# Later landings in the plan of a hybrid attention, retention and MLP block, tiles on both sides of a step's own work, sigmoids moved, last root on ScalarE

## Chip, cores and metric

One Trainium2 chip, all 8 cores, no communication between them: each core computes 128 of the 1,024 tokens (16 of each block of 128) and reads all weights and all tokens itself. The metric is the device time of the slowest core in microseconds (us). ACT is ScalarE, DVE is VectorE, PE is TensorE, SP is the queue that issues the DMAs.

## What is computed

A decoder block in fp32, cut to what matters here:

```
u = RMSNorm(h)                      # h: 16 meta tokens + 1024 tokens, 1024 features
y_da  = 8 heads of differential attention (two softmax maps, ALiBi, causal), normed per head
y_ret = 4 heads of retention (decay instead of softmax), normed per head, * silu(gate_out)
h += W_o(sigmoid(g_a) * (y_da @ W_da) + sigmoid(g_r) * (y_ret @ W_ret))
h += W_down(relu(RMSNorm(h) @ W_up)^2)
out = RMSNorm(h) * final gain       # meta positions dropped
```

## The kernel before

**Tiles.** Weights come as 184 tiles of 128 x 1024 fp32 (512 KB), and the tokens, as values for the sums, as 8 more (`x`). A product in nearly full precision takes three TensorE passes: high by high, high by rest, rest by high. So nearly every tile is first rounded by ACT to its high part (`w_hi`, line 1045, called by `high_part`), then DVE takes the rest (`w_lo`, line 662, `low_part`), and only then does PE use it (lines 674 to 676, `passes`).

**The plan.** `make_plan` writes the order of TensorE's work by hand as 279 steps. In the order of time: keys `K` of the 8 attention heads (quarters q), with the scores `S h 0`, `S h 1` of the head before, its transposed probabilities `T h` and rows of the gates between them; then, for each of 8 feature tiles d, the retention's sums `retU d` and value rows `retV d-1` (two tiles a step pair); attention's sums `daU d` with `daV`; then the projections `wr`, `wd`, the merged branches `mT`, the output projection `wo`, the transposed stream `uT`, and the MLP's `up`, `fT`, `down`. PE raises one semaphore, `pe_step`, after each step. Each engine walks through the same list, and an engine's own work for a step (`run(step)`) waits until PE has ended that step: for `retU d`, ACT rounds the sum (`pur_hi`), DVE takes its rest (`pur_lo`).

**The planner.** `step_ns` gives each step a cost, `BEGIN` sums them. `place_tiles` walks through the tiles in the order of their DMAs. It finds each a cell that is free, counts a transfer (`TRANSFER_NS` 1,620, landed `LATENCY_NS` 2,100 after it), and puts the rounding into a modelled queue of ACT and the rest into one of DVE (class `Queue`, `put`). The queues hold each engine's own work: what it does ahead of a step (`SCALAR_FIRST`, `VECTOR_FIRST`) and after it (`scalar_work`, `vector_work`). `put` answers with a step; the engine does the tile at the begin of that step, ahead of its FIRST work. A tile that the model starts between the FIRST work and the end of a step has no such place: `max(..., self.last + 1, least)` moves it to the begin of the next step, behind the own work of this one.

**In-order queues.** ACT, DVE and SP work strictly in this order. A rounding whose tile has not landed holds up all that is behind it on ACT.

**Special work.** Ahead of `retU 3` ACT turns the gates into sigmoids (two of 128 x 1024) and silu (128 x 2048). Ahead of `retU 1` to `retU 7` ACT rounds the attention's probabilities (`a_hi`, key tile d-1 ahead of `retU d` at first), and DVE takes their rest (`a_lo`). DVE's `S h 1` also makes the rests of the keys of head h+1 (`low_keys`). SP loads the core's own tokens `x_res` behind `wd half 0` (line 620). At the end, after `down half 1`, DVE adds the stream, ACT sums the squares, DVE does mean and inverse root by 12 small instructions (lines 1555, 1300, 1291 to 1297), scales two halves (line 1559), and SP stores them (line 650).

Of the kernel before, what the change touches and what calls it, by code (L numbers as in the profile page):

```python
# [182 lines left out]
TRANSFER_NS, LATENCY_NS = 1620, 2100  # L183
FIRST_TRANSFER_NS, TOKENS_NS = -8700, {("K", 0): 1, ("K", 1): 9}
# [22 lines left out]
def vector_work(s):  # L207

    kind = s[0]
    if kind == "K":  # L210
        return {0: (0, 2000), 3: (0, 1250)}.get(s[2]) if s[1] >= 2 else None
    if kind == "gate":
        return (0, 2000) if s[1:] in ((2, 5), (3, 4)) else None
# [6 lines left out]
    if kind == "S":  # L220
        return 0, 4000 if s[2] and 2 <= s[1] + 1 < DA_HEADS else 1550
# [16 lines left out]
class Queue:  # L238

    def __init__(self, work, first, begin):  # L240
        self.own = []
        for i, s in enumerate(PLAN):
            if s in first:
                self.own.append((BEGIN[i], first[s], i))
            if work(s):
                after, ns = work(s)
                self.own.append((BEGIN[i + 1] + after, ns, i))
        self.now, self.last = begin, -1

    def put(self, earliest, ns, latest, least, most):  # L250

        while True:
            release, own_ns, step = self.own[0] if self.own else (math.inf, 0, len(PLAN))
# [4 lines left out]
            self.now, self.last = waits, step
            self.own.pop(0)
        self.now = start + ns  # L260
        under_way = int(np.searchsorted(BEGIN, start, side="right")) - 1
        return start, max(min(under_way, step, most), self.last + 1, least)


def place_tiles(cells):
# [22 lines left out]
    for tile in STREAM:  # L288
# [21 lines left out]
        least, most = 0, most_of[tile]  # L310
        if tile[0] != "x":
# [5 lines left out]
            least = hi_behind[tile] + 1  # L317
        start, step = scalar.put(wish, SCALAR_NS, due[tile] - 3000, least, most)
        split_at[tile] = step, start
        start, step = vector.put(start + SCALAR_NS + HAND_NS, VECTOR_NS, due[tile] - 1400, step, most)  # L320
        low_at[tile] = step, start
        assert tile[0] == "x" or step <= FIRST_USE[tile], (tile, PLAN[step], start, use, split_at[tile], vector.last)
# [51 lines left out]
    "fin": "half of the result is there", "out": "half of the result is stored",  # L374
# [3 lines left out]
def build(nc, t):  # L378
    ctx = ExitStack()
    with ctx:  # L380
# [73 lines left out]
        cells += [(w_at + 4 * PITCH, ("S", 6, 1), ("retU", 0), "k_lo", DA_HEADS),  # L454
                  (hi_at, ("S", 6, 1), ("retU", 1), "k_lo", DA_HEADS),
# [139 lines left out]
        def _(sp):  # L595
# [26 lines left out]
            def load_gain():  # L622
# [4 lines left out]
                      (("wd half", 0), load_own), (("down", 2 * KT), load_gain)]  # L627
# [1092 lines left out]
```

## Time and profile before

| | |
|---|---|
| median of 3 runs | 593.36 us (589.92 to 605.26) |
| the profiled execution | 590.05 us |
| its slowest core (6) | span 588.2 us |
| its other cores | 580.1 to 587.5 us |
| busy on core 6: PE, DVE, ACT | 543.1, 383.8, 316.1 us |

The rows below are of core 6 unless they name another. Times in the rows are from the span's start. "Busy" PE counts a matmul's whole modelled time, so a slower clock shows as longer matmuls, not as idle time. A line can be a helper's: 1045 is every copy of ACT. The 1.85 us between span and time lie around the program.

### The profile page before, as it was taken

To read this page: it belongs to the slowest core of one execution; us is meant where nothing else is said; L and a number is where in the kernel's file an instruction comes from. 1 tells how busy PE (TensorE), PEld (TensorE's weight loads), DVE (VectorE), ACT (ScalarE), POOL (GpSimd) and SP (SyncE) were. 2 spreads that over 40 slices of the span, in tenths; PEclk is the share of its full clock that TensorE was granted. 3 is DMA by queue.
4 is the path that set the end of the run, shared out by engine and by line. 5 is a ranking of instruction groups with operands and counts; after the bars stand their busy time and mean duration, and the time that the engine had idled before them with its cause. 6 is when DMAs were issued, how large, how long until landed. Compare 5 with 4: busy or idle time off the path is not lost.

```text
span 588.2 us, 7094 instructions; the slowest of 8 cores (580.1 to 588.2 us)
## 1 busy us (share of the span) xinstructions
PE 543.1 (92%) x2716; PEld 453.1 (77%) x2716; DVE 383.8 (65%) x514; ACT 316.1 (54%) x412; POOL 0.2 (0%) x4
## 2 busy tenths in 40 slices
PE   1999899999999999989996999999999869999994
PEld 1987576998789779856785787888888657888883
DVE  3997572565467666769565575624426858999995
ACT  4875462614534653366678356314326647877771
POOL 0000000000000000000000000000000000000000
PEclk9999999999999899978897899999999989999998
DMA  7999655013130131496482435564329999999941
GB/s 223 328 337 327 234 158 162 1 42 138 37 108 21 53 107 47 126 293 180 170 286 72 163 132 183 201 221 160 122 74 304 320 337 313 328 345 328 320 192 37
DMA packets 30530, 110.71 MB, mean 188 GB/s; under 512 B 3520, under 2 KB 3776, under 8 KB 30368
## 3 DMA queue, kind: packets, MB, share of 16 engines
q1 hardware_dynamic: 30496, 110.25, 56.8%
q8 instruction: 22, 0.36, 0.2%
q14 instruction: 12, 0.10, 0.1%
HBM read 109.71 MB, written 0.52 MB: 187 GB/s over the span
## 4 chain that ended last, share of the span: by engine, by line
PE 75%; DVE 8%; DMA 8%; ACT 6%; issue 3%; SPq 0%; DVEq 0%; ACTq 0%
PE psum L674 21%; PE psum L675 20%; PE psum L676 20%; DMA x_res<-in_x_own 3%; PE psum L806 3%; DVE w_lo L662 3%; DMA w_raw<-in_w 3%; PE psum L805 3%; PE psum L714 2%; PE psum L908 2%; DMA xt_raw<-in_xt 2%; PE psum L698 1%; PE psum L812 1%; ACT w_hi L1045 1%; DVE xt_raw L1322 1%
## 5 line engine op out<-in xcount | busy, mean ns | idle before, releaser
L662 DVE TENSOR_TENSOR w_lo<-w_raw,w_hi 128x1024 fp32r<-128x1024 f32 x170 | 199.1, 1220 | 47.7 <-ACT w_hi L1045 47.1
L1045 ACT ACTIVATE w_hi<-w_raw 128x1024 fp32r<-128x1024 f32 x170 | 174.2, 1057 | 71.2 <-DMA w_raw<-in_w 42.0
L674 PE MATMUL psum<-xt_hi,w_hi 128*128 128x348 f32 x192 | 63.6, 331 | 12.1 <-DVE xt_lo L1311 12.1
L675 PE MATMUL psum<-xt_lo,w_hi 128*128 128x348 f32 x192 | 62.6, 326 | 0.0
L676 PE MATMUL psum<-xt_hi,w_lo 128*128 128x348 f32 x192 | 62.6, 326 | 0.0
L674 PEld LDWEIGHTS psum<-xt_hi,w_hi 128*128 128x128 f32 x192 | 36.9, 192 | 13.6 <-issue 13.0
L674 PE MATMUL psum<-w_hi,xo_hi 128*128 128x512 f32 x84 | 37.8, 451 | 2.0 <-DVE w_lo L662 2.0
L1110 ACT ACTIVATE z<-z,few 128x1044 f32<-128x1044 f32 x16 | 18.7, 1166 | 36.1 <-DVE few L1390 35.9
L1385 DVE CUSTOM_DVE_ANT_0 z<-psum,bias 128x1044 f32<-128x1044 f32 x16 | 19.9, 1245 | 27.1 <-PE psum L806 27.1
L675 PEld LDWEIGHTS psum<-xt_lo,w_hi 128*128 128x128 f32 x192 | 36.8, 192 | 0.0
L676 PEld LDWEIGHTS psum<-xt_hi,w_lo 128*128 128x128 f32 x192 | 36.8, 192 | 0.0
L676 PE MATMUL psum<-w_hi,xo_lo 128*128 128x512 f32 x84 | 35.6, 423 | 0.0
L675 PE MATMUL psum<-w_lo,xo_hi 128*128 128x512 f32 x84 | 35.5, 422 | 0.0
L674 PE MATMUL psum<-a_hi,x_hi 128*128 128x512 f32 (+2 forms) x88 | 31.7, 360 | 0.0
L675 PE MATMUL psum<-a_lo,x_hi 128*128 128x512 f32 (+2 forms) x88 | 31.1, 354 | 0.0
L676 PE MATMUL psum<-a_hi,x_lo 128*128 128x512 f32 (+2 forms) x88 | 31.1, 354 | 0.0
L1045 ACT ACTIVATE a_raw<-psum,few 128x96 f32<-128x96 f32 (+3 forms) x40 | 10.3, 350 | 31.8 <-PE psum L812 31.8
L674 PE MATMUL psum<-w_hi,uT_hi 128*128 128x512 f32 x64 | 25.4, 396 | 0.4 <-issue 0.4
L674 PE MATMUL psum<-w_hi,fT_hi 128*128 128x512 f32 x64 | 25.2, 394 | 0.0
L675 PE MATMUL psum<-w_lo,uT_hi 128*128 128x512 f32 x64 | 25.1, 392 | 0.0
L675 PE MATMUL psum<-w_lo,fT_hi 128*128 128x512 f32 x64 | 25.0, 391 | 0.0
L676 PE MATMUL psum<-w_hi,fT_lo 128*128 128x512 f32 x64 | 25.0, 391 | 0.0
(205 smaller groups left out, 1088.6 us busy)
## 6 DMA issues: line engine op xcount, KB each, us to landing
w_raw<-in_w SPq DMA_DIRECT2D x184, 512.0 KB, 13.0
xt_raw<-in_xt SPq DMA_DIRECT2D x8, 522.0 KB, 12.0
x_raw<-in_w SPq DMA_DIRECT2D x8, 512.0 KB, 5.7
decay<-in_decay SPq DMA_DIRECT2D x1, 1504.0 KB, 9.4
bias<-in_dist SPq DMA_DIRECT2D x1, 522.0 KB, 3.4
xo_raw<-in_xo SPq DMA_DIRECT2D x1, 512.0 KB, 16.6
xq<-in_x_own SPq DMA_DIRECT2D x1, 512.0 KB, 17.5
x_res<-in_x_own SPq DMA_DIRECT2D x1, 512.0 KB, 18.5
```

The lines of the kernel that those rows point to most:

```text
L662: return engine.tensor_tensor(lo[:, :], raw[:, 0:lo.shape[-1]], hi[:, :].bitcast(F32), ALU.subtract)
L674: nc.tensor.matmul(out, st_hi, mv_hi, start=first, stop=False)
L675: nc.tensor.matmul(out, st_hi, mv_lo, start=False, stop=False)
L676: return nc.tensor.matmul(out, st_lo, mv_hi, start=False, stop=last)
L698: mm = nc.tensor.matmul(psum[:, OWN_BANKS[half], :], xo_gain[:, k, :], w_raw[tile][:, halves[half]], start=k == 0, stop=k == KT - 1)
L714: mm = nc.tensor.transpose(psum[:, bank, n * P:(n + 1) * P], src, ident[:, :])
L805: nc.tensor.matmul(out, q_hi[:, c, h, :], ks[h % 2][c][:, part], start=True, stop=False)
L806: mm = nc.tensor.matmul(out, q_lo[mine, h, :], ks[h % 2][c][mine, part], start=False, stop=True)
L908: mm = nc.tensor.matmul(psum[:, 4 + h // 4, (h % 4) * P:(h % 4 + 1) * P], pud[d % 2][:, h, :], w_raw[tile][:, h * P:(h + 1) * P], start=d ...
L1045: return nc.scalar.activation(dst, src, func, scale=scale)
L1110: nc.scalar.activation(z[:, c, 0:LQ], z[:, c, 0:LQ], ACT.Exp, bias=nb[:, c:c + 1], scale=DA_SCALE, accum_out=esum[:, c:c + 1]).then_inc(S[ ...
L1385: nc.vector.tensor_tensor_reduce(z[:, c, 0:LQ].rearrange("p (n k) -> p n k", n=3), psum[:, SCORE_BANKS[0]:SCORE_BANKS[0] + 3, 0:PART], bia ...
```

## The change

1. **Later landings:** `LATENCY_NS` goes from 2,100 to 3,600, and `FIRST_TRANSFER_NS` by as much the other way; so only tiles that wait for a cell land later in the model.
2. **Slots:** a step i has two places for tiles, 2i at its begin, and 2i+1 behind its FIRST work and ahead of its own work.
3. **Costs and order:** some costs of DVE in the model are raised by about 0.5 us; `low_keys` moves from `S h 1` to `S h 0`.
4. **Sigmoids** go from `retU 3` to `daU 3`, with a Sqrt of one column behind them that loads its table. Silu stays. DVE waits for them ahead of `ret_m`.
5. **Cells:** two cells open at `gate 2 2` and `gate 2 3` instead of `S 6 1`; `x_res` is loaded behind `ydT 1` instead of `wd half 0`, and its cell closes at `ydT 0`.
6. **End:** DVE puts the last gain on while ACT squares; ACT takes the root, DVE its reciprocal and one Newton step. Then DVE scales 640 columns and ACT 384 in parallel; SP stores the one part, ACT's queue the other.

```diff
-TRANSFER_NS, LATENCY_NS = 1620, 2100
-FIRST_TRANSFER_NS, TOKENS_NS = -8700, {("K", 0): 1, ("K", 1): 9}
+TRANSFER_NS, LATENCY_NS = 1620, 3600
+FIRST_TRANSFER_NS, TOKENS_NS = -10200, {("K", 0): 1, ("K", 1): 9}
@@ vector_work
-        return {0: (0, 2000), 3: (0, 1250)}.get(s[2]) if s[1] >= 2 else None
+        return {0: (100, 2550), 3: (0, 1250)}.get(s[2]) if s[1] >= 2 else None
-        return (0, 2000) if s[1:] in ((2, 5), (3, 4)) else None
+        return (200, 2550) if s[1:] in ((2, 5), (3, 4)) else None
-        return 0, 4000 if s[2] and 2 <= s[1] + 1 < DA_HEADS else 1550
+        return 0, 4050 if s[2] == 0 and 2 <= s[1] + 1 < DA_HEADS else 1550
@@ SCALAR_FIRST
-                ... ("retU", 3): 4500, ...
+                ... ("retU", 3): 3200, ("daU", 3): 5000, ...
@@ Queue
-                self.own.append((BEGIN[i], first[s], i))
+                self.own.append((BEGIN[i], first[s], 2 * i))
-                self.own.append((BEGIN[i + 1] + after, ns, i))
+                self.own.append((BEGIN[i + 1] + after, ns, 2 * i + 1))
-        under_way = int(np.searchsorted(BEGIN, start, side="right")) - 1
-        return start, max(min(under_way, step, most), self.last + 1, least)
+        under_way = 2 * int(np.searchsorted(BEGIN, start, side="right")) - 1
+        return start, max(min(under_way, slot, most), self.last + 1, least)
@@ cells
-        cells += [(w_at + 4 * PITCH, ("S", 6, 1), ("retU", 0), "k_lo", DA_HEADS),
-                  (hi_at, ("S", 6, 1), ("retU", 1), "k_lo", DA_HEADS),
+        cells += [(w_at + 4 * PITCH, ("gate", 2, 2), ("retU", 0), "kf", DA_HEADS),
+                  (hi_at, ("gate", 2, 3), ("retU", 1), "k_lo", DA_HEADS),
@@ sync
-                      (("wd half", 0), load_own), (("down", 2 * KT), load_gain)]
+                      (("ydT", 1), load_own), (("down", 2 * KT), load_gain)]
@@ scalar, down half
+                    if part == 1:
+                        act.wait_ge(S["o_sum_sq"], 2)
+                        act.wait_ge(S["e_part"], 1)
+                        nc.scalar.activation(e_sd[:, 0:1], e_ss[:, 1:2], ACT.Sqrt, bias=e_ms[:, 0:1], scale=1.0 / D)\
+                            .then_inc(S["e_sd"], 1)
+                        act.wait_ge(S["o_gain"], 2)
+                        act.wait_ge(S["e_rs"], 1)
+                        copy(out_st[:, out_parts[1]], out_st[:, out_parts[1]], e_rs[:, 0:1]).then_inc(S["fin_act"], 1)
+                        act.wait_ge(S["fin_act"], 1)
+                        nc.scalar.dma_start(t["out"][:, out_parts[1]], out_st[:, out_parts[1]]).then_inc(S["out"], 16)
@@ scalar, walk (vector's likewise with rests_until and low_at)
-                while tile and split_at[tile][0] == i:
-                    high_part(tile)
-                    tile = next(waiting, None)
+                round_until(2 * i)
...
                 if step == ("retU", 3):
-                    act.wait_ge(S["gate_out"], 8)
+                    copy(gate_out[:, :, :], gate_out[:, :, :], func=ACT.Silu).then_inc(S["sig"], 1)
+                if step == ("daU", 3):
                     for branch in (gate_a, gate_r):
-                        copy(branch[:, :], branch[:, :], func=ACT.Sigmoid)
-                    copy(gate_out[:, :, :], gate_out[:, :, :], func=ACT.Silu).then_inc(S["sig"], 1)
+                        copy(branch[:, :], branch[:, :], func=ACT.Sigmoid).then_inc(S["sig"], 1)
+                    copy(e_sd[:, 1:2], ones[:, 0:1], func=ACT.Sqrt)
...
+                round_until(2 * i + 1)
                 if reads(step):
                     ended(*step)
                     run(step)
@@ vector, down half
-                    link(nc.vector.tensor_tensor(e_ms[:, 0:1], e_ss[:, 0:1], e_ss[:, 1:2], ALU.add))
-                    mean(e_ms[:, 1:2], e_ms[:, 0:1], D)
-                    rsqrt(e_rs[:, 0:1], e_ms[:, 1:2], e_nt[:, 0:1])
-                    for half in range(2):
-                        nc.vector.scalar_tensor_tensor(out_st[:, halves[half]], h_own[:, halves[half]], e_rs[:, 0:1],
+                    nc.vector.tensor_tensor(out_st[:, cols], h_own[:, cols], g_fin[:, cols], ALU.mult)\
+                        .then_inc(S["o_gain"], 1)
...
+                    dve.wait_ge(S["e_sd"], 1)
+                    link(nc.vector.reciprocal(e_rs[:, 0:1], e_sd[:, 0:1]))
+                    link(nc.vector.tensor_tensor(e_nt[:, 0:1], e_rs[:, 0:1], e_rs[:, 0:1], ALU.mult))
+                    link(nc.vector.scalar_tensor_tensor(e_nt[:, 0:1], e_nt[:, 0:1], -0.5, e_ms[:, 1:2], ALU.mult, ALU.mult))
+                    nc.vector.scalar_tensor_tensor(e_rs[:, 0:1], e_nt[:, 0:1], 1.5, e_rs[:, 0:1], ALU.add, ALU.mult)\
+                        .then_inc(S["e_rs"], 1)
...
+                    nc.vector.tensor_scalar(out_st[:, out_parts[0]], out_st[:, out_parts[0]], e_rs[:, 0:1], None,
+                                            ALU.mult).then_inc(S["fin"], 1)
```

## Rows read from the trace of the kernel before

**Rows 1.** All cores: span and mean granted clock of TensorE.
```profile
core 0: 580.5 us, clock 0.982
...
core 6: 588.2 us, clock 0.967
```

**Rows 2.** Windows of 50 and 5 us: busy by engine, granted clock, DMA share, GB/s.
```profile
250.00:300.00 50.00, 46.36 (x181) 34.24 (x180) 34.32 (x53) 32.88 (x50) 0.00 (x0) 0.83 0.70 220
300.00:350.00 50.00, 42.43 (x207) 35.85 (x206) 30.39 (x33) 31.36 (x36) 0.00 (x0) 0.90 0.40 141
350.00:400.00 50.00, 49.55 (x283) 43.26 (x282) 24.86 (x38) 18.69 (x28) 0.00 (x0) 1.00 0.62 217
...
500.00:550.00 50.00, 50.00 (x229) 41.18 (x228) 47.46 (x50) 38.67 (x46) 0.00 (x0) 1.00 1.01 328
...
310.00:315.00 5.00, 4.27 (x12) 3.44 (x13) 2.72 (x3) 4.97 (x6) 0.00 (x0) 0.66 0.05 11
```

**Rows 3.** Timeline of PE: start, length, what, and the idle time ahead of it.
```profile
254.92 0.40 PE L805 MATMUL psum<-ks,q_hi 128*128 128x348 f32 x1 [1.74 <-ACT a_raw L1045]
...
280.42 0.43 PE L805 MATMUL psum<-ks,q_hi 128*128 128x348 f32 x1 [1.88 <-DVE few L1385]
...
310.73 0.76 PE L674 MATMUL psum<-w_hi,pur_hi 128*128 128x512 f32 x1 [2.85 <-DVE w_lo L662]
...
322.36 0.76 PE L674 MATMUL psum<-w_hi,pur_hi 128*128 128x512 f32 x1 [3.35 <-DVE w_lo L662]
...
334.34 0.50 PE L674 MATMUL psum<-w_hi,pur_hi 128*128 128x512 f32 x1 [1.37 <-DVE w_lo L662]
...
468.86 0.50 PE L674 MATMUL psum<-w_hi,mT_hi 128*128 128x512 f32 x1 [2.33 <-DVE mT_lo L1303]
474.73 1.11 PE L714 MATMUL psum<-ident,merged 128*128 128x128 f32 x4 [2.85 <-DVE merged L1511]
484.90 0.66 PE L714 MATMUL psum<-ident,h_own 128*128 128x128 f32 x4 [1.89 <-DVE h_own L1521]
```

**Rows 4.** What PE waited for on core 0: line, releaser, us in total, times, longest.
```profile
PE psum L812 <- DVE z L1400: 2.7, 1, 2.7
```

**Rows 5.** Timeline of DVE behind `retU 2` and `retU 3`.
```profile
308.70 0.75 DVE L1311 SCALAR_TENSOR_TENSOR pur_lo<-psum,vecs,pur_hi 128x512 fp32r<-128x512 f32 x1 [1.03 <-ACT pur_hi L1045]
309.37 2.35 DVE L662 TENSOR_TENSOR w_lo<-w_raw,w_hi 128x1024 fp32r<-128x1024 f32 x2
...
319.46 0.96 DVE L1303 TENSOR_TENSOR a_lo<-a_raw,a_hi 128x768 fp32r<-128x768 f32 x1 [6.74 <-ACT a_hi L1045]
```

**Rows 6.** Timeline of ACT at `T 5` and ahead of `retU 3`.
```profile
250.68 2.19 ACT L1045 ACTIVATE w_hi<-w_raw 128x1024 fp32r<-128x1024 f32 x2 [7.78 <-DMA w_raw<-in_w]
...
312.19 1.28 ACT L1045 ACT_TABLE_LOAD   x1
313.48 1.06 ACT L1045 ACTIVATE gate_a<-gate_a 128x1024 f32<-128x1024 f32 x1
...
316.79 1.91 ACT L1045 ACTIVATE gate_out<-gate_out 128x2048 f32<-128x2048 f32 x1
```

**Rows 7.** Timeline of DVE from `mT 0` to `uT 0`.
```profile
468.72 4.62 DVE L662 TENSOR_TENSOR w_lo<-w_raw,w_hi 128x1024 fp32r<-128x1024 f32 x4
...
484.15 0.69 DVE L1521 TENSOR_TENSOR h_own<-psum,x_res 128x512 f32<-128x512 f32 x1 [4.61 <-DMA x_res<-in_x_own]
```

**Rows 8.** Timeline of DVE at the end.
```profile
581.80 0.16 DVE L1555 TENSOR_TENSOR few<-few 128x1 f32<-128x1 f32 x1 [0.92 <-ACT junk L1213]
...
584.31 1.41 DVE L1559 SCALAR_TENSOR_TENSOR out_st<-h_own,few,g_fin 128x512 f32<-128x512 f32 x2
```

**Rows 9.** Groups by line and form: busy and mean ns, idle before.
```profile
L1045 ACT ACTIVATE a_hi<-a_raw 128x384 fp32r<-128x384 f32 x1 | 0.5, 510 | 0.0
...
L1248 ACT ACTIVATE few<-few 128x2 f32<-128x2 f32 x1 | 0.2, 205 | 4.7 <-DVE few L1329 4.7
...
L1404 DVE TENSOR_SCALAR bias<-bias 128x1044 f32<-128x1044 f32 x7 | 4.9, 698 | 0.0
```

More of the change, by code:

```diff
@@ L309, in place_tiles @@
             continue
[L310 removed]
+        least, most = 0, 2 * most_of[tile]
         if tile[0] != "x":
@@ L316, in place_tiles @@
             take(tile, n, hi_behind)
[L317 to L322, printed above, removed]
+            least = 2 * (hi_behind[tile] + 1)
+        start, slot = scalar.put(wish, SCALAR_NS, due[tile] - 3000, least, most)
+        split_at[tile] = slot, start
+        start, slot = vector.put(start + SCALAR_NS + HAND_NS, VECTOR_NS, due[tile] - 1400, slot, most)
+        low_at[tile] = slot, start
+        assert tile[0] == "x" or slot <= 2 * FIRST_USE[tile], (tile, PLAN[slot // 2], start, use, split_at[tile], vector.last)
     return raw_cell, hi_cell, behind, hi_behind, first, split_at, low_at
@@ L373 @@
     "fT_lo": "their rest is there", "o_sum": "half of the last sum is there", "o_sum_sq": "ScalarE summed its squares",
-    "fin": "half of the result is there", "out": "half of the result is stored",
+    "o_gain": "VectorE put the last gain on half of the sum", "e_rs": "the last 1 / rms is there",
+    "e_part": "half of the mean square is there", "e_sd": "ScalarE took the root of the whole",
+    "fin": "VectorE's part of the result is there", "fin_act": "ScalarE's part of the result is there", "out": "half of the result is stored",
 }
@@ L1571, in _, with rests_until @@
             parts = 0
-            waiting = iter(lows)
-            tile = next(waiting)
+            waiting = list(lows)
+            def rests_until(slot):
+                while waiting and low_at[waiting[0]][0] <= slot:
+                    low_part(dve, nc.vector, waiting.pop(0)).then_inc(S["w_lo"], 1)
             nc.vector.memset(ones[:, :], 1.0)
@@ L1582, in _ @@
                 if k == 0:
-                    low_part(dve, nc.vector, tile).then_inc(S["w_lo"], 1)
-                    tile = next(waiting)
+                    low_part(dve, nc.vector, waiting.pop(0)).then_inc(S["w_lo"], 1)
                 if k >= 3:
@@ L1594, in _ @@
             for i, step in enumerate(PLAN):
-                while tile and low_at[tile][0] == i:
-                    low_part(dve, nc.vector, tile).then_inc(S["w_lo"], 1)
-                    tile = next(waiting, None)
+                rests_until(2 * i)
                 if step in (("score", 3), ("score", 5)):
```

68 lines of the change are left out of this document (39 added, 29 removed).

## The prediction, written before the changed kernel was seen

> **What bounds the kernel now.** I read four views. The page first: on core 6, the slowest, PE is busy for 543.1 of 588.2 us. No other engine comes near, so the sum is made of the moments in which PE stands still, and of slow ones. Second, the windows with the granted clock [rows 2]: PE had 0.83 of its clock from 250 to 300 us and 0.90 from 300 to 350, so 0.17 x 50 = 8.5 us and 0.10 x 50 = 5.0 us of clock were lost there, in stretches at the lower of the two levels, 1.2 GHz. They stand beside PE's idle times. Over the cores [rows 1] the same shows: core 6 lost (1 - 0.967) x 588.2 = 19.4 us of clock, core 0 (1 - 0.982) x 580.5 = 10.4, and the spans differ by 7.7. So most of what makes the slowest core the slowest is clock. Third, the timeline of PE, for its idle times [rows 3]: behind the start, eight of 1.4 us or more hold 18.3 us. Three, of 7.6 us together, lie where the retention's value rows wait for a rest of DVE. Fourth, the timelines of DVE and ACT there, to see what each did instead of the thing that was wanted.
>
> **The slots.** At 310.73 PE had waited 2.85 us for the rest of a tile of `retV 1` [rows 3]. DVE stood idle for 1.03 us for the rounded sum of `retU 2`, took its rest (0.75), and only then did two tiles in 2.35 us [rows 5]. The tiles' high parts had been there: no wait for ACT stands ahead of these two. `retV 1` doesn't need the rest of `retU 2`: one step later would do. The tile stood behind it because the plan had no place between `a_lo` and the own work; slot 2i+1 is that place. With it the first tile's rest is there 1.03 + 0.67 + the own sum's rounding sooner, which is before `retU 2` ends. I take the whole 2.85 back, and with the same reading the 1.37 at 334.34, whose tile stands behind `retU 4` in the same way. What moves back instead is `pur_lo`. Its reader is `retV 2`, behind the `retV 1` pair and one more sum, 2.8 and 3.8 us by the plan's step costs; two tiles of 1.2 us fit ahead of it.
>
> **The sigmoids.** At 322.36 PE had waited 3.35 us [rows 3]; DVE had stood 6.74 us for `a_hi` [rows 5], and ACT was at the gates [rows 6]: load 1.28, two sigmoids of 1.06, load 1.28, silu 1.91, together 6.6 us. One load and the sigmoids go, so 3.4 us; and the tile moves ahead of `pur_lo` (0.74). ACT also gets to the block about 1.8 us sooner, as two roundings fit into its idle time ahead of `pur_hi`. So the rest is there 5.9 us sooner, at 316.4. But PE is sooner too: by the 2.85 us above and by the clock lost from 310 to 315 us, (1 - 0.66) x 5 = 1.7 [rows 2], so its `retU 3` ends at 314.5 instead of 319.0. 1.9 us of waiting stay; 1.4 are won. Ends: nothing, if ACT gets there no sooner; 3.35, if the tiles that the new plan puts ahead of the block are fewer. I take 1.4. The sigmoids with two loads (2 x 1.28 + 2 x 1.06 + 0.2 [rows 9] = 4.9 us) now lie in `daU 3`, where PE works for 7 us on end (its step cost) and ACT is busy for 18.7 us of 50 [rows 2]: nothing, hidden by ACT's idle time; without that cover its copy for `daU 3` would be late by the block, 4.9 us once. The branches need the sigmoids only behind the last `wr`.
>
> A load is priced here by the trace: the next ACTIVATE starts at 313.48, 1.29 us after the load's start [rows 6]. The Trainium skill (ScalarE: Activation LUTs, What ACT_TABLE_LOAD costs) puts a switch at 2.66 us, a drain included. The trace differs: no drain shows around these loads. By the page the load that goes would be worth 1.4 us more, and the block in `daU 3` would be 7.7 us, longer than the step, and 0.7 us of it would show.
>
> **Later landings.** At `T 5` ACT stood 7.78 us for a tile and then did two roundings in 2.19 [rows 6], ahead of its copies of the probabilities. PE waited 1.74 us at 254.92 for ACT's copies. The model took the second tile as landed; with 1.5 us more it stands behind the copies, which start about a rounding sooner: 0.9 (ends 0 and 1.74). At 468.86, 2.33 us for `mT_lo` [rows 3]: ACT there stands in front of late tiles in the same way. One of the two ahead of it moves behind, the other stays: 1.2 (ends 0 and 2.33). The 2.85 at 474.73 I leave: DVE does four rests in 4.62 us first [rows 7], since the model holds them to be urgent, and neither their due times nor DVE's load there change (ends 0 and 2.85).
>
> **`low_keys` sooner.** 2.5 us of DVE move from between the last scores and the combining of a head to where DVE waits for PE. For heads 0 to 5 the keys' 11 us of PE (four step costs of 2.86) hide either order. For head 6 only four rows of gates lie between: core 0 shows 2.7 us of PE waiting for the combined maps [rows 4], core 6 none, its PE being slow there. I take it all for core 0 and nothing for core 6. The 1.88 at 280.42 is DVE too, three rests ahead of the scores of head 7; DVE's load ahead of it is about the same, so I take half, 0.9 (ends 0 and 1.88).
>
> **`x_res`.** DVE waited 4.61 us for it [rows 7], PE 1.89 [rows 3]. By the step costs it is now issued 10.3 us sooner (two `wr`, three `wd`, `wd half 0`), and 4.61 suffice: 1.9. It moves past some tiles of `up` on SP's queue, which land one transfer later, 1.6 us in the plan, and are used behind `uT`; uncovered, it would cost those 1.6 once.
>
> **The end.** From the last sum of squares to the end of the second half: 581.80 to 585.72, 3.9 us [rows 8]. Now: a root of one column, 0.2 (nearest row, 128 x 2, 205 ns [rows 9]), four small instructions of DVE at a pitch of 0.19, 0.8, then both parts at once: 384 columns of ACT 0.51, 640 of DVE 0.70 x 640/1044 = 0.43 [rows 9], and some 0.2 for the hand-overs. Together 1.7; 2.2 won (ends 1.5 and 2.5). The gain's product (0.7) lies beside ACT's square. The stores remain; ACT's queue issues one, so they don't follow each other.
>
> **The clock.** 13.5 us of it are lost in 250 to 350. The slow stretches there follow idle times that mostly go. Bounds 0 and 13.5; I take 6, less than half, since 1.9 us stay at `retU 3` and some at `T 5`, and since which core gets a slow stretch changes from one to the next [rows 1].
>
> **The sum,** core 6: 2.85 + 1.37 + 1.4 + 0.9 + 1.2 + 0.9 + 1.9 + 2.2 + 6 = 18.7 us; span 588.2 - 18.7 = 569.5. Core 0: 580.5 less about 14, so still below it. With the 1.85 us around the span 571.4, against the profiled 590.05; I say 571. The median shown, 593.36, is 3.3 above the profiled run, of three runs 15 us apart; against it 571 is -3.8%, against the profiled one -3.2%.
>
> **Rivals.**
> *A, the waits only move.* DVE still meets `a_hi` first at `retU 3`, so its 3.35 us stay, the new places make PE wait for other rests, and the slow stretches stay as they are. For it: the model doesn't know that DVE's `a_lo` waits for ACT's block, and one idle time suffices for a slow stretch. Then the gain is 2.85 + 1.37 + 1.9 + 2.2 and half of the small terms, about 9: 581.
> *B, slower.* Slot 2i+1 puts `w_lo` ahead of the own work. If the tile's high part isn't there, DVE stands, and `pur_lo` or the logits behind it are late; PE then waits for these. DVE has waited up to 6.74 us for ACT [rows 5]. It decides once such a wait is longer than the cover (the 6.6 us of steps above less rounding and rest of the sum, 1.4: about 5) by more than 2.7 us in each of seven `retU` steps, 18.7 together; with 4 us beyond the cover each it is 28, so 571 + 28 = 599. Against it: the two tiles at 309.37 didn't wait for their high parts.
> *C, more of the clock comes back.* If all slow stretches between 250 and 350 go, 7.5 more: 564.
> *D, the MLP takes it back.* DVE is busy for 47.5 us of 50 from 500 to 550, and the DMA share is 1.01 [rows 2]. If PE, 3 us sooner relative to the cells' release, runs into the rests, those 3.1 us of `mT` and `x_res` come back as waits there: 574, inside the forecast's own range.
>
> **How the numbers follow.** The forecast (565 to 578, with D) 0.65, A (578 to 586) 0.18, C (below 565) 0.13, B 0.04. The range leaves out the outer half of C and B and the top of A: 561 to 582. A measurement of this kernel can tell about 2% from no change, here 581.5 against the median, 578.3 against the profiled run. Faster by over 2%: the forecast, C and a part of A, 0.80; within 2% 0.16; slower 0.04.
>
> **What would show it.** Right: no `w_lo` wait of PE at `retV 1` and `retV 3`; one of about 2 us at `retV 2`; one table load and silu ahead of `retU 3`, two loads in `daU 3` and no wait beside them; no wait for `x_res`; 2.85 us still at `mT 1`; 3.9 us at the end now about 1.7; granted clock of 250 to 350 above 0.90 on the slowest core. Wrong: new idle times of PE at `S`, `T` or in the MLP behind DVE, DVE waiting for roundings ahead of its own work, or the slow stretches as long as before.

## The result and the profile after

The changed kernel takes 590.18 us (median of four runs, 582.16 to 599.05) beside 591.93 us for the kernel before. In some executions of either kernel the cores of one die or of both have a lower granted clock, as in the two longest of these four (597.32 and 599.05 us), so ratios here and below compare executions without that, and where too few are left, stretches or single cores are compared instead. The ratio is 0.9863 with an interval of 0.982 to 0.9906. So the kernel is 1.4% faster, about 8 us, where 19 were forecast; a change below 2% counts as the same. The profiled execution took 583.04 us, against 590.05 before. The slowest core is now core 1.

All cores, span and mean granted clock (answers [rows 1]):

```profile
core 0: 575.3 us, clock 0.984
core 1: 581.2 us, clock 0.973
...
core 5: 572.5 us, clock 0.986
core 6: 581.1 us, clock 0.974
```

Windows of core 1, columns as in [rows 2]:

```profile
200.00:250.00 50.00, 46.46 (x233) 39.94 (x232) 32.45 (x50) 21.41 (x34) 0.00 (x0) 0.93 0.20 64
250.00:300.00 50.00, 44.47 (x185) 32.94 (x184) 33.37 (x49) 30.74 (x48) 0.00 (x0) 0.90 0.68 216
300.00:350.00 50.00, 47.53 (x254) 41.74 (x254) 34.81 (x40) 32.79 (x39) 0.00 (x0) 0.97 0.61 192
...
500.00:550.00 50.00, 50.00 (x233) 41.29 (x232) 46.87 (x49) 37.32 (x43) 0.00 (x0) 1.00 1.00 332
```

From 250 to 350 us the granted clock (the column behind the engines) rose, on core 1 to 0.90 and 0.97: 6.5 us of clock lost there instead of 13.5 on the slowest core before. But in the window from 200 to 250 PE now stands for 3.54 us and has 0.93 of its clock, 3.5 us more.

The timeline of PE names the places (answers [rows 3, 4]):

```profile
216.00 0.43 PE L809 MATMUL psum<-ks,q_hi 128*128 128x348 f32 x1 [1.76 <-DVE few L1404]
...
239.33 0.42 PE L809 MATMUL psum<-ks,q_hi 128*128 128x348 f32 x1 [1.78 <-DVE few L1404]
...
262.66 0.43 PE L809 MATMUL psum<-ks,q_hi 128*128 128x348 f32 x1 [1.79 <-DVE few L1404]
...
272.39 1.20 PE L816 MATMUL psum<-ident,z 128*128 128x128 f32 x9 [1.73 <-DVE z L1419]
...
320.24 0.47 PE L678 MATMUL psum<-w_hi,pur_hi 128*128 128x512 f32 x1 [2.47 <-DVE w_lo L666]
...
462.57 0.50 PE L678 MATMUL psum<-w_hi,mT_hi 128*128 128x512 f32 x1 [1.98 <-DVE mT_lo L1322]
...
468.44 1.12 PE L718 MATMUL psum<-ident,merged 128*128 128x128 f32 x4 [2.85 <-DVE merged L1531]
...
571.62 0.50 PE L678 MATMUL psum<-w_hi,fT_hi 128*128 128x512 f32 x1 [1.04 <-DVE w_lo L666]
```

The waits of `retV 1`, `retV 3` and `uT 0` are gone, that of `retV 2` is smaller (2.47 us). Three are new, at `S 4 1`, `S 5 1` and `S 6 1`, on all eight cores: PE wants to write the scores of the second map over those of the first, and VectorE has not read them (line 1404). A fourth new one, of 1.04 us, stands at the last tile of the MLP, and one of 0.7 us at `gate 3 0`.

What VectorE did before the first of them (core 1):

```profile
213.56 1.23 DVE L666 TENSOR_TENSOR w_lo<-w_raw,w_hi 128x1024 fp32r<-128x1024 f32 x1 [3.52 <-ACT w_hi L1049]
214.70 1.24 DVE L1404 CUSTOM_DVE_ANT_0 z<-psum,bias 128x1044 f32<-128x1044 f32 x1
...
216.17 2.50 DVE L1322 TENSOR_TENSOR ks<-kf,ks 64x1044 fp32r<-64x1044 f32 x2
218.70 1.25 DVE L1404 CUSTOM_DVE_ANT_0 z<-psum,bias 128x1044 f32<-128x1044 f32 x1
```

It stood 3.52 us for ScalarE's rounding of a tile, the keys' tile of head 6, took its rest, and only then read the scores, 2.0 us later than in `low_back`, shown below. The keys' rests (`ks`, 2.50 us) follow at once, and the scores of the second map come last.

**Where the time went, stretch by stretch.** The ends of the steps are the increments of `pe_step` in each core's trace; below are the lengths between them, averaged over the eight cores (us). The last column is from PE's end to the end of the span.

| kernel | S 3 0 to K 7 3 | to T 7 | to retV 7 1 | to daV 7 | to mT 1 | to up 0 0 | to PE's end | end |
|---|---|---|---|---|---|---|---|---|
| before | 55.5 | 41.7 | 64.4 | 85.0 | 30.7 | 13.6 | 90.4 | 8.1 |
| after | 62.3 | 41.1 | 56.9 | 84.4 | 29.6 | 12.5 | 91.7 | 6.6 |
| slots_alone | 54.8 | 41.3 | 60.5 | 84.7 | 30.3 | 14.4 | 92.7 | 8.1 |
| low_back | 54.8 | 41.3 | 56.9 | 84.4 | 29.3 | 12.2 | 94.1 | 6.6 |
| cost_split | 61.9 | 39.9 | 57.4 | 84.4 | 29.7 | 12.2 | 94.7 | 6.6 |
| lat_2100 | 62.3 | 41.0 | 53.7 | 84.8 | 30.0 | 11.8 | 92.3 | 6.6 |
| low_alone | 61.8 | 40.3 | 65.5 | 84.9 | 30.4 | 14.7 | 90.4 | 8.1 |
| lb_lat | 54.8 | 40.6 | 57.3 | 85.1 | 30.2 | 11.7 | 90.4 | 6.6 |
| lb_silu | 54.8 | 39.9 | 53.0 | 84.4 | 29.4 | 11.7 | 91.7 | 6.6 |
| lb_lsm | 54.8 | 41.0 | 52.6 | 85.0 | 28.1 | 11.5 | 90.4 | 6.6 |
| own_late | 55.0 | 40.7 | 52.7 | 85.1 | 28.5 | 17.5 | 90.3 | 6.6 |
| sig_back | 55.4 | 40.3 | 60.8 | 84.4 | 29.8 | 11.8 | 91.7 | 6.6 |
| low_last | 55.4 | 41.3 | 52.8 | 84.8 | 28.0 | 11.6 | 90.4 | 6.6 |
| best | 55.0 | 40.4 | 53.1 | 85.0 | 27.8 | 12.1 | 90.4 | 6.6 |

The change wins 7.5 us in the retention and 4.9 us elsewhere, and loses 6.8 where the keys of heads 6 and 7 are made and 1.3 in the MLP: 12.4 - 8.1 = 4.3. The mean span fell by 6.4; of the other 2, 1.8 lie before `S 3 0`, whose end came at 193.0 us instead of 194.8. `cost_split`, with the same work up to there, ends it at 195.0, so I don't put these 1.8 down to the change.

The MLP's column (to PE's end) needs a caution. In the four kernels measured together first (`slots_alone`, `low_back`, `cost_split`, `lat_2100`) it is 92.3 to 94.7 us, and there 2.8 to 4.4 us of clock are lost in it on average, though PE waits for 1.0 us at most. In the other traces none is lost in that stretch. `low_back` and `lb_silu` have the same MLP and differ by 2.4 us. So these four numbers say nothing on the edits, and what took the clock stays open.

### The profile page after: what moved, and what is told of

Same layout as the page of the kernel before. It is cut to its first block, busy times and chain, and to the rows that moved or that the text cites. A ratio compares the mean times of both kernels' runs of the same rounds, so it can differ in the third digit from the quotient of the medians.

```text
span 581.2 us, 7096 instructions; the slowest of 8 cores (572.5 to 581.2 us)
## 1 busy us (share of the span) xinstructions
PE 541.1 (93%) x2716; PEld 453.0 (78%) x2716; DVE 383.3 (66%) x508; ACT 319.2 (55%) x416; POOL 0.2 (0%) x4
## 4 chain that ended last, share of the span: by engine, by line
PE 76%; DVE 8%; DMA 6%; ACT 6%; issue 4%; SPq 0%; ACTq 0%; DVEq 0%
PE psum L678 21%; PE psum L680 20%; PE psum L679 20%; DMA w_raw<-in_w 4%; DVE w_lo L666 3%; PE psum L810 2%; PE psum L912 2%; PE psum L809 2%; PE psum L718 2%; DMA xt_raw<-in_xt 2%; PE psum L702 1%; PE psum L816 1%; ACT w_hi L1049 1%; DVE xt_raw L1341 1%; PE psum L834 1%
## 5 line engine op out<-in xcount | busy, mean ns | idle before, releaser
L678 PE MATMUL psum<-xt_hi,w_hi 128*128 128x348 f32 x192 | 65.1, 339 | 11.2 <-DVE xt_lo L1330 11.2
L680 PE MATMUL psum<-xt_hi,w_lo 128*128 128x348 f32 x192 | 64.1, 334 | 0.0
L679 PE MATMUL psum<-xt_lo,w_hi 128*128 128x348 f32 x192 | 64.1, 334 | 0.0
L678 PEld LDWEIGHTS psum<-xt_hi,w_hi 128*128 128x128 f32 x192 | 38.2, 199 | 12.7 <-issue 12.0
L1114 ACT ACTIVATE z<-z,few 128x1044 f32<-128x1044 f32 x16 | 18.7, 1167 | 44.3 <-DVE few L1409 40.7
L678 PE MATMUL psum<-w_hi,xo_hi 128*128 128x512 f32 x84 | 36.1, 430 | 2.2 <-DVE w_lo L666 2.2
L679 PEld LDWEIGHTS psum<-xt_lo,w_hi 128*128 128x128 f32 x192 | 38.1, 198 | 0.0
L680 PEld LDWEIGHTS psum<-xt_hi,w_lo 128*128 128x128 f32 x192 | 38.0, 198 | 0.0
L680 PE MATMUL psum<-w_hi,xo_lo 128*128 128x512 f32 x84 | 34.3, 409 | 0.0
L1404 DVE CUSTOM_DVE_ANT_0 z<-psum,bias 128x1044 f32<-128x1044 f32 x16 | 19.9, 1243 | 11.6 <-PE psum L810 11.5
L1386 DVE TENSOR_TENSOR kf<-psum,rbc 128x1044 f32<-128x1044 f32 x8 | 9.9, 1244 | 26.0 <-PE psum L680 19.9
L809 PE MATMUL psum<-ks,q_hi 128*128 128x348 f32 x48 | 20.6, 429 | 6.7 <-DVE few L1404 5.3
## 6 DMA issues: line engine op xcount, KB each, us to landing
xt_raw<-in_xt SPq DMA_DIRECT2D x8, 522.0 KB, 12.1
```

Of the source, the lines that this page charges most:

```text
L678: nc.tensor.matmul(out, st_hi, mv_hi, start=first, stop=False)
L679: nc.tensor.matmul(out, st_hi, mv_lo, start=False, stop=False)
L680: return nc.tensor.matmul(out, st_lo, mv_hi, start=False, stop=last)
L809: nc.tensor.matmul(out, q_hi[:, c, h, :], ks[h % 2][c][:, part], start=True, stop=False)
L1114: nc.scalar.activation(z[:, c, 0:LQ], z[:, c, 0:LQ], ACT.Exp, bias=nb[:, c:c + 1], scale=DA_SCALE, accum_out=esum[:, c:c + 1]).then_inc(S[ ...
L1386: nc.vector.tensor_tensor(kf[h == 1][:, :].rearrange("p (n k) -> p n k", n=3), psum[:, b:b + 3, 0:PART], rbc[:, :].rearrange("p (n k) -> p ...
```

## Experiments

**The keys' rests and their price: four kernels.** The first three vary the changed kernel, `slots_alone` the kernel before. The kernel before took 595.38 us beside them; the changed kernel was not run again there, so it is compared by ratio and by stretch.

`cost_split`: the move stays, but the plan charges it to the later step.

```diff
-        return 0, 4050 if s[2] == 0 and 2 <= s[1] + 1 < DA_HEADS else 1550
+        return 0, 4050 if s[2] and 2 <= s[1] + 1 < DA_HEADS else 1550
```

> The changed kernel with one edit of the model: the 4,050 ns of S h 0 on DVE become 1,550 there and 4,050 at S h 1, so the planner no longer holds the rest of K 6 and K 7 (and of gate 2 5) to be urgent ahead of the logits of S 4 0, S 5 0 and S 6 0. What the engines do for a step, low_keys behind S h 0 too, stays. Theory 1, the order did it: PE's three waits for the logits (1.92, 1.78 and 1.78 us on core 6 at 217, 239 and 262) fall to 0.8 or nothing, with part of the slow clock behind them; T 7 ends some 4 to 7 us sooner, time 577 (575 to 580). Theory 2, the later landings did it, or theory 3, low_keys in S h 0 did it: the three waits stay at 1 us or more, since both are as in the changed kernel; time 583.

`low_back`: the same edit, and VectorE does the work there too.

```diff
-                    if n[1] == 0 and 2 <= n[0] + 1 < DA_HEADS:
+                    if n[1] and 2 <= n[0] + 1 < DA_HEADS:
```

> The same plan of tiles as in cost_split, but low_keys is done behind S h 1 again, as in the kernel before. Theory 1: no logits waits of more than 0.8 us either, and time within 3 us of cost_split; it should show again PE's wait for the combined maps at T 6 that core 0 of the kernel before had (2.7 us). Theory 3: only here do the three waits go, and it is 4 us or more faster than cost_split.

`lat_2100`: the changed kernel with `LATENCY_NS` 2,100 and `FIRST_TRANSFER_NS` -8,700.

> The changed kernel with LATENCY_NS 2,100 and FIRST_TRANSFER_NS -8,700 again; the plan still puts K 6 and K 7 ahead of the logits of S 4 0 and S 5 0. Theory 1: the waits at 217 and 239 stay (1.7 to 2.2 us), time within 3 us of the changed kernel, 580 to 586. Theory 2: they go, and time falls to 578 or less.

`slots_alone`: the kernel before with the places 2i and 2i+1 and nothing else (the `Queue` and walk parts of the diff).

> The kernel before with the slots alone (both places for tiles on ACT and DVE; costs, landings, low_keys, sigmoids, x_res and the end as before). If the slots give what the prediction took for them: no wait of PE for a rest at retV 1 and retV 3 (2.85 and 1.37 us before), the one at retV 2 (3.35) stays at 3 or more as the sigmoids are still there, no logits waits of more than 1 us at 190 to 265; time 585 to 587 against 590 to 592 before. If the slots were what costs: waits of PE for logits in 200 to 265 show up here too.

Measured: `cost_split` 585.93 us, ratio 0.9856 (0.9825 to 0.9886), where its first theory had 577; `low_back` 579.04, 0.9734 (0.9706 to 0.9763); `lat_2100` 583.15, 0.9798 (0.9766 to 0.983); `slots_alone` 588.24, 0.9889 (0.9859 to 0.9919). So the slots alone bring 1.1%, and the changed kernel without the move wins 2.7%. That `low_back` is 6.9 us faster than `cost_split`, with the same plan of tiles, is what the third theory asked for: the work behind `S h 0` costs, not the order alone. `lat_2100` (0.9798) is no slower than the changed kernel (0.9863): of the wait at `retV 2` 0.8 us are left there, and its retention is 3.2 us shorter.

`cost_split` took the waits at `S 4 1` and `S 5 1` away, and PE waits at `K 6 0` and `K 7 0` instead (PE, then DVE, core 1):

```profile
218.85 0.40 PE L678 MATMUL psum<-xt_hi,w_hi 128*128 128x348 f32 x1 [1.98 <-DVE w_lo L666]
```

```profile
213.37 1.24 DVE L1404 CUSTOM_DVE_ANT_0 z<-psum,bias 128x1044 f32<-128x1044 f32 x1 [2.64 <-PE psum L810]
...
214.84 2.49 DVE L1322 TENSOR_TENSOR ks<-kf,ks 64x1044 fp32r<-64x1044 f32 x2
217.36 1.23 DVE L666 TENSOR_TENSOR w_lo<-w_raw,w_hi 128x1024 fp32r<-128x1024 f32 x1
```

The scores are read at once, but now the tile stands behind the keys' rests. Between `S h 0` and the first quarter of the next keys VectorE owes the logits, a tile and, since the move, 2.5 us more. `low_back` shows the room there was (DVE, core 1):

```profile
212.70 1.24 DVE L1404 CUSTOM_DVE_ANT_0 z<-psum,bias 128x1044 f32<-128x1044 f32 x1 [2.64 <-PE psum L810]
...
214.06 1.22 DVE L666 TENSOR_TENSOR w_lo<-w_raw,w_hi 128x1024 fp32r<-128x1024 f32 x1
216.25 1.25 DVE L1404 CUSTOM_DVE_ANT_0 z<-psum,bias 128x1044 f32<-128x1044 f32 x1 [0.97 <-PE psum L810]
...
217.72 2.50 DVE L1322 TENSOR_TENSOR ks<-kf,ks 64x1044 fp32r<-64x1044 f32 x2
```

0.97 us of idle time between the tile and the second scores is all there is for 2.5 us. The waits are of that size: 2.5 - 0.97 = 1.5, measured 1.8 to 2.0, at the scores or at the keys, whichever stands last. In turn `low_back` has a wait of 2.7 us at `T 6` on every core, which the move was to take away; in the changed kernel half of the cores have none and half 1.7:

```profile
264.27 1.20 PE L816 MATMUL psum<-ident,z 128*128 128x128 f32 x9 [2.67 <-DVE z L1419]
```

And the clock follows too. The window from 200 to 250 us of core 1 without the move:

```profile
200.00:250.00 50.00, 50.00 (x276) 43.43 (x275) 35.40 (x58) 23.34 (x41) 0.00 (x0) 1.00 0.28 101
```

So on core 1 two waits of 1.8 us came with 3.5 us of clock; they cost 7, in a window where PE had neither idle time nor a slow moment.

**`low_alone`:** the kernel before with the move alone (both lines above, on the old code). From here on, in the kernel before too, `S 3 0` ends at 208 to 212 us on some cores and at 193 to 198 on the others, so I give no ratio and compare the stretches behind it.

> The kernel before, with one edit: the rests of the next head's keys are taken behind S h 0 and no longer behind S h 1, and counted there. Nothing computed is left out. Theory that the move itself costs (DVE owes the first step of the next keys, the logits and one weight tile within one stretch, whoever stands first): the two runs with the move stay 61.9 to 62.2 us between the end of S 3 0 and the end of K 7 3, those without it 54.8 to 55.5; so this one should show about 62 in that stretch, gain at most 2 us at T 6 and S 7, and end 4 to 6 us above the kernel before, about 600. Rival theory, that only the new places behind a step's FIRST work make the move dear: the stretch stays at 55.5 and the time within 1 us of the kernel before, or 1 to 2 below.

613.55 us beside 605.74. The keys' stretch is 61.8 us, as in the changed kernel (6.3 above the kernel before), and the waits at `S 4 1` and `S 5 1` stand on every core (PE, core 7):

```profile
215.94 0.43 PE L805 MATMUL psum<-ks,q_hi 128*128 128x348 f32 x1 [1.75 <-DVE few L1385]
...
237.76 0.42 PE L805 MATMUL psum<-ks,q_hi 128*128 128x348 f32 x1 [1.78 <-DVE few L1385]
```

So neither the new places nor the later landings make them. The gain in the next stretch, to `T 7`, is 1.4 us.

**Latency, silu and what is best.** All on top of `low_back`. `lb_lat` adds the edit of `lat_2100`.

> The changed kernel with the rests of the keys behind S h 1 again and with the old latency of landings in the plan. Nothing computed is left out. Theory that the later landings leave a wait at retV 2 (2.3 us on average, and the steps from T 7 to retV 7 1 took 56.8 us with 3,600 ns and 53.7 with 2,100): the stretch takes about 54, the waits of S 6 0 and S 7 1 come back (1.3 and 1 us), and the kernel ends 1 to 2 us below the one with only the keys' rests moved back, about 577. Rival theory, that the later landings are worth what the forecast took them for: 2 to 3 us above it, 582.

`lb_silu` makes silu behind the rounding of the probabilities:

```diff
-                if step == ("retU", 3):
-                    copy(gate_out[:, :, :], gate_out[:, :, :], func=ACT.Silu).then_inc(S["sig"], 1)
...
                         high_probs(a_hi, a_raw, j, slice(DA_AT[j], DA_AT[j + 1])).then_inc(S["a_hi"], 1)
+                if step == ("retU", 3):
+                    copy(gate_out[:, :, :], gate_out[:, :, :], func=ACT.Silu).then_inc(S["sig"], 1)
```

> The changed kernel with the rests of the keys behind S h 1 again, and at retU 3 ScalarE rounds the probabilities first and makes silu behind them. Nothing computed is left out. Theory that the wait ahead of retV 2 (2.1 to 3.5 us on all cores) is VectorE's wait for those probabilities, held up by the table load and silu (1.28 and 1.91 us): the wait falls to below 0.7, and the kernel ends 2 to 3 us below the one with only the keys' rests moved back, about 576.5. Rival theory, that the wait moves to the sum's rounding of retU 3 and the tile behind it: the stretch from T 7 to retV 7 1 stays at 56.8 and the time at 579.

`lb_lsm` has both, and VectorE's work behind `wd half` counted 1,000 instead of 1,350 ns.

> The changed kernel with four edits: the rests of the keys behind S h 1 again, the old latency of landings, silu behind the probabilities at retU 3, and VectorE's work behind wd half counted 0.35 us cheaper, which puts a tile of wo ahead of the merged branches' own work. Nothing computed is left out. Theory that the terms add: from T 7 to retV 7 1 about 53, from the end of daV 7 to the end of mT 1 as before or 1 us less, and 574 to 576 in all, below every other variant. Rival theory, that one weight tile more ahead of the merged branches' rest makes PE wait at wo 0 instead: 1 to 3 us above the variant with the old latency alone.

`lb_lat`: 591.85 us; the retention's stretch stayed at 57.3, so the expected 54 did not come, and the wait at `S 6 0` came back (1.4 us on average). The old latency shortened the retention by 3.2 us in `lat_2100` and by nothing here; why, no run shows. But the MLP took 90.4 us against 91.7 in `lb_silu`, beside which it ran. The later landings put the last tile of the MLP one place later, and PE waits 1.0 us for it; with the old latency that wait is gone. `lb_silu`: 586.91 us, of which the profiled execution, with a granted clock of 0.983 or more on every core, took 571.42 us, beside 590.66 for the like execution of the kernel before (0.967). PE's wait at `retV 2` went on all cores, from 2.3 us on average to none. VectorE's timeline tells why; first `low_back`, then `lb_silu`, core 1:

```profile
311.42 0.96 DVE L1322 TENSOR_TENSOR a_lo<-a_raw,a_hi 128x768 fp32r<-128x768 f32 x1 [5.45 <-ACT a_hi L1049]
```

```profile
307.67 0.96 DVE L1322 TENSOR_TENSOR a_lo<-a_raw,a_hi 128x768 fp32r<-128x768 f32 x1 [1.95 <-ACT a_hi L1049]
```

VectorE waited for the probabilities behind silu. With 1.5 us less of clock lost, the stretch is 3.9 us shorter.

`lb_lsm`: 584.83 us beside 605.74, behind `S 3 0` 370.0 us against 389.4 before and 385.1 after (sums of the table's rows), of which the silu, the latency and the plan's merged branches have their parts. The last is worth about 2 us: the stretch to `mT 1` is 28.1 us against 30.2 in `lb_lat`. PE's wait for `merged` at `mT 1`, which the prediction left at 2.85 us and which is 1.3 to 2.9 in `lb_lat` and `lb_silu`, is gone on all eight cores: that tile of `wo` now stands ahead of the merged branches' own work. The wait at `wo 0` stays, 2.8 to 3.3 us on half of the cores (1.8 on average, 1.5 in `lb_lat`); so the rival, which had a new wait there and a slower kernel, did not hold.

**`best`** is the kernel of `lb_lsm` on another chip.

> The kernel of lb_lsm once more, beside the kernel before on another chip: the rests of the next head's keys behind S h 1, the old latency of landings, silu behind the probabilities at retU 3, a tile of wo ahead of the merged branches. Nothing computed is left out. Theory that its terms add: its stretches behind S 3 0 were 14 us shorter than those of the changed kernel (369.8 against 384.9 us on average over the cores), so it ends about 570, ratio to the kernel before 0.955 to 0.965. Rival theory, that the MLP, whose DMA is busy all the time, takes the gain back where it starts earlier: 92 to 95 us for the MLP instead of 90.4, and 574 to 577 in all.

586.33 us beside 605.62. Its stretches repeat those of `lb_lsm` to 0.6 us in each, and the MLP stays at 90.4. Of the cores with a granted clock above 0.95, the slowest takes 568.8 to 570.3 us in its executions, that of the kernel before 585.7 to 591.8. That is 3 to 4% and, with `lb_silu` (567.5 to 570.1 by the same measure), the best of the kernels here; a ratio with an interval I don't have.

**`own_late`:** `lb_lsm` with `x_res` loaded behind `wd half 0`, its cell closed there.

```diff
-                      (("ydT", 1), load_own), (("down", 2 * KT), load_gain)]
+                      (("wd half", 0), load_own), (("down", 2 * KT), load_gain)]
```

> The kernel of lb_lsm, but the core's own tokens are loaded behind wd half 0 as in the kernel before. Nothing computed is left out. It sizes the step of the prediction that took 1.9 us for this load. Theory as predicted: PE waits 1.5 to 3 us at uT 0 on most cores, the stretch from mT 1 to up 0 0 is 2 to 3 us longer (11.5 to 14), and the kernel ends 1.5 to 2.5 us above the one with the early load. Rival theory: the MLP waits for DMA anyway and absorbs it, less than 0.5 us.

592.72 us, 6.4 above `best`, and the stretch to `up 0 0` is 5.4 to 6 us longer: three times what was expected. PE, then DVE, core 3:

```profile
464.24 1.12 PE L718 MATMUL psum<-ident,h_own 128*128 128x128 f32 x4 [6.03 <-DVE h_own L1541]
```

```profile
463.49 0.69 DVE L1541 TENSOR_TENSOR h_own<-psum,x_res 128x512 f32<-128x512 f32 x1 [6.42 <-DMA x_res<-in_x_own]
```

The transfer took 18.3 us from issue to landing here and 18.5 in the kernel before (core 6), and it is issued behind `wd half 0`. From there to the end of `wo half 0`, behind which `uT 0` wants it, PE now takes 13.4 us instead of 19.9, since its waits at `wo 0` (but for 0.5 us) and `mT 1` are gone on this core. So what PE won ahead of `uT 0` it waits there.

**`sig_back`:** `low_back` with both sigmoids ahead of silu at `retU 3`, removed from `daU 3`, and the plan's costs of the two steps changed with them (4,500 and 2,400).

```diff
                 if step == ("retU", 3):
+                    for branch in (gate_a, gate_r):
+                        copy(branch[:, :], branch[:, :], func=ACT.Sigmoid).then_inc(S["sig"], 1)
                     copy(gate_out[:, :, :], gate_out[:, :, :], func=ACT.Silu).then_inc(S["sig"], 1)
```

> The changed kernel with the rests of the keys behind S h 1, and both sigmoids ahead of silu at retU 3 again, the root's table still loaded at daU 3. Nothing computed is left out. It sizes the step of the sigmoids. Theory that silu and what stands ahead of it are the wait of retV 2 one for one: 2.1 us of sigmoids make PE's wait there 4.4 us instead of 2.3, and with the clock the stretch from T 7 to retV 7 1 goes from 56.9 to about 60, the time about 3 us above the variant without this edit (579). Rival theory, as predicted: 1.4 us, since silu in its new place pays a part of what the sigmoids did.

595.61 us. The stretch is 60.8 us, 3.9 longer than `low_back`'s. The wait is (PE, core 1)

```profile
319.85 0.76 PE L678 MATMUL psum<-w_hi,pur_hi 128*128 128x512 f32 x1 [5.46 <-DVE w_lo L666]
```

against this in `low_back`:

```profile
313.66 0.47 PE L678 MATMUL psum<-w_hi,pur_hi 128*128 128x512 f32 x1 [2.66 <-DVE w_lo L666]
```

On average the wait is 5.7 us instead of 2.3, longer than the 4.4 expected: ahead of the probabilities ScalarE does 3.3 us more, since the two sigmoids (2.0) bring a second table load (1.3). That is PE's wait nearly one for one.

**`low_last`:** `lb_lsm` with the move for the last head alone, counted there in the plan too.

```diff
-                    if n[1] and 2 <= n[0] + 1 < DA_HEADS:
+                    if n[1] == (n[0] != DA_HEADS - 2) and 2 <= n[0] + 1 < DA_HEADS:
```

> The kernel of lb_lsm, but for the last head alone the rests of the keys are taken behind S 6 0, where no keys of another head follow. Nothing computed is left out. Theory that the move costs only where keys of the next head but one wait for VectorE: the stretch from S 3 0 to K 7 3 stays at 54.8 us, the 2.7 us wait of T 6 goes on the cores that have it, and the kernel ends 0.5 to 2 us below the one without this edit. Rival theory, that the 2.5 us are owed wherever they stand: PE waits 1.8 us or more at S 6 1 or at S 7 0, and the time is the same or higher.

587.48 us, 1.1 above `best`. The keys' stretch stays free (54.8 to 55.1 on six cores), and `T 6` waits 0.5 us on average instead of 2.0. But PE waits 2.2 to 2.3 us at `S 7 1` on all cores (0.6 on average in `best`; core 1):

```profile
272.86 0.42 PE L809 MATMUL psum<-ks,q_hi 128*128 128x348 f32 x1 [2.33 <-DVE few L1404]
```

The rival held in its outcome: a wait of over 1.8 us in the scores of head 7, and no gain in time. That the plan puts more rests ahead of these scores is my reading of it, not shown.

## Why the prediction was wrong

**The step that failed is `low_keys` sooner.** It said that the keys' 11 us of PE hide either order and took nothing for it. It looked at who waits for the keys' rests and for the combining. It did not ask what else VectorE owes where the 2.5 us went: the logits of `S h 0`, whose banks PE writes over one step later, and the rest of the next keys' tile, due at once behind. Room was for 1 us. The keys' stretch is 6.8 us longer (55.5 to 62.3), and the move alone does it, shown from both sides: 6.3 by `low_alone`, 7.5 taken back by `low_back`. It is 3.9 us of waiting on average, the rest clock lost beside it. How the wait arises is the mechanism of rival B, VectorE standing for a rounding ahead of its own work; but it stands at `S`, not at `retU`, needs no slot 2i+1, and its price is 7 us, not 28.

**The slots: right in the place.** The waits at `retV 1` and `retV 3` (2.85 and 1.37, [rows 3]) are gone. `slots_alone` shortens the stretch by 3.9 us, clock included. The wait at `retV 2` rose from 3.5 to 5.5 us there, since PE arrives sooner at a tile that ScalarE's block still holds up; the step counted that, but under the sigmoids.

**The sigmoids: 1.4 forecast behind the slots; undone alone, 3.4 of waiting, 3.9 of the stretch** (`sig_back`). The two numbers price different things: the step offset the sigmoids' gain by PE's earlier arrival, which belongs to the slots, and had the clock in a term of its own. Together the two steps were to take 5.6 us of waiting out of the retention (2.85 + 1.37 + 1.4), and 5.0 went (7.7 to 2.7 per core); with the clock the stretch won 7.5. At `retV 2` 1.9 us were to stay, and 2.47 do on core 1. So here the prediction held. In `daU 3` they cost nothing, as predicted: its stretch fell from 85.0 to 84.4. Behind the two sigmoids ScalarE even waits (core 1):

```profile
379.51 1.28 ACT L1049 ACT_TABLE_LOAD   x1
380.81 1.06 ACT L1049 ACTIVATE gate_a<-gate_a 128x1024 f32<-128x1024 f32 x1
381.77 1.04 ACT L1049 ACTIVATE gate_r<-gate_r 128x1024 f32<-128x1024 f32 x1
382.83 1.28 ACT L1049 ACT_TABLE_LOAD   x1
384.12 0.20 ACT L1049 ACTIVATE few<-ones 128x1 f32<-128x1 f32 x1
384.23 1.04 ACT L1049 ACTIVATE w_hi<-w_raw 128x1024 fp32r<-128x1024 f32 x1
390.33 0.69 ACT L1049 ACTIVATE pud<-psum,vecs 128x512 f32<-128x512 f32 x1 [5.06 <-PE psum L834]
```

The next function starts 1.29 to 1.30 us behind each load, the whole block is 4.8 us, and 5 us are to spare. The Trainium skill (ScalarE: Activation LUTs, What ACT_TABLE_LOAD costs) puts a switch at 2.66 us with a drain; the trace does not agree, here either, and the measured 1.3 decides.

**Later landings: 1.8 less of waiting forecast ahead of the retention, 1.6 more measured.** The waits at `T 5` and of the logits at 280 us went, but on core 1 1.79, 1.73, 0.67 and 1.34 us stand at `S 6 1`, `T 6`, `gate 3 0` and `S 7 0`, the first of them again by the moved rests. Over the cores the waits from `K 7 3` to `T 7` rose from 3.9 to 5.5 us; that the stretch is still 0.6 us shorter is clock, of which 3.2 us less are lost in it. The wait for `mT_lo`, which PE meets at `wo 0`, is 1.98 us on this core; the stretch won 1.1, as forecast (1.2). A term was missing: the last tile of the MLP, one place later, 1.3 us.

**`x_res`: 1.9 forecast, 1.1 seen** in its stretch, where PE's waits had been 1.5 us on average. In the faster kernel (`own_late`) the same move is worth 5.4 to 6.

**The end: 2.2 forecast, 1.5 measured** on every core (8.1 to 6.6). The chain on the engines did what was said. Here it is, core 1 (answers [rows 8]):

```profile
576.31 0.29 ACT L1223 ACTIVATE few<-few 128x1 f32<-128x1 f32 x1
...
576.71 0.16 DVE L1587 RECIPROCAL few<-few 128x1 f32<-128x1 f32 x1 [0.24 <-ACT few L1223]
...
577.48 0.55 DVE L1594 TENSOR_SCALAR out_st<-out_st,few 128x640 f32<-128x640 f32 x1
577.54 0.61 ACT L1049 ACTIVATE out_st<-out_st,few 128x384 f32<-128x384 f32 x1 [0.94 <-DVE few L1590]
578.07 0.35 SPq L654 DMA_DIRECT2D out<-out_st  x1
578.19 0.37 ACTq L1229 DMA_DIRECT2D out<-out_st  x1
```

576.31 to 578.15 is 1.84 us instead of 3.92, so 2.1 won. The step stopped there. From the last scaled column to the end of the span it is 3.05 us instead of 2.48: 0.6 went to the stores.

**The clock: 6 forecast, 6.0 won where it was looked for.** Over the cores 10.6 us were lost from 250 to 350 before and 4.6 after (1 minus the granted clock, times 50 us, in each window). Of the 10.6, 0.7 fell into PE's idle time and cost nothing, so 5.3 were won for work. But 3.2 were lost anew from 200 to 250, beside the new waits.

**The waits in sum.** From `K 7 3` to `retV 7 1` PE's waits of over 0.6 us summed to 11.7 us per core before and to 8.1 after: 3.6 net, where the waits of slots, sigmoids, `T 5` and logits were to give 7.4. Nearly all that is missing stands ahead of `T 7`. The 2.85 us of `merged` stayed, as said.

**Rival A.** The measured 583.04 us lies within its range, 578 to 586, but most of its mechanism did not come. The waits of the retention's value rows went but for 2.5 us, and so did most of the slow stretches from 250 to 350 us. New waits did come elsewhere, as it said, but not by the new places: `low_alone` has those at `S 4 1` and `S 5 1` without them, `slots_alone` none. That its number fits is luck.

In sum, on average over the cores: one step had the wrong sign, by 6.8 us; the waits ahead of `T 7` came out 3.4 us worse than forecast and those of the retention 0.6; the MLP took 1.3, and `x_res` and the stores were 0.8 and 0.7 too large. That leaves 5.1 of the 18.7 us, where the table has 4.3; most of the difference is the clock that fell into idle time. Without that one edit the kernel wins 2.7% (`low_back`, four executions of each kernel or more). By that ratio it would take 574 us against the profiled 590.05, an estimate that lies within the range forecast. With silu moved as well it wins 3.3%, by a single execution of each kernel (`lb_silu`).

## What to carry over

Work that is moved to a moment where its engine waits is free only if nothing else is due there: list all that the engine owes between two steps of PE, with the time by which each is wanted (a bank to be written over is such a time), and compare the sum with the idle time in that stretch, not over the kernel. Where a function's table and a long activation stand in an in-order queue, put behind them what nobody waits for, and ahead of them what someone does. And count up to twice its length for a wait in a stretch at full clock, if the trace shows slow stretches behind others of its size.

## What the hardware showed beyond that

Two waits of 1.8 us, 23 us apart, in a stretch that had been busy without a break, came with as much loss in clock as in waiting on core 1 (3.54 us idle, 3.5 of clock in one window); over the cores it was 3.9 us of waiting and 2.5 more of clock. In the retention the waits that went gave back less with them: in `lb_silu` 2.3 us of waiting brought 3.9.

The store of 192 KB from ScalarE's queue landed later than larger ones from SP's. DMA issues of the end, core 1 after and core 6 before: operands, queue, KB each, median us to landing:

```profile
out<-out_st SPq DMA_DIRECT2D x1, 320.0 KB, 2.2
out<-out_st ACTq DMA_DIRECT2D x1, 192.0 KB, 2.6
```

```profile
out<-out_st SPq DMA_DIRECT2D x2, 256.0 KB, 2.1
```

Whether the queue, the shorter rows (384 columns instead of 512) or the other store under way at once make it, no run here tells apart.
